# Prompt attention of a two-layer hybrid decoder: query tiles from the first to the last in place of from the last to the first

**Trace summary.** One profiled execution on the slowest core, in us unless ns is written; L12 is line 12 of the kernel. 1 busy time (PEld: TensorE's weight loads), 2 busy tenths in 40 slices (PEclk: granted clock), 3 DMA queues, 4 the chain that ended last, 5 costly groups with the idle time before them and its releaser, 6 DMA issues. The chain is left out here.

```text
span 3997.3 us, 83594 instructions
## 1 busy us (share of the span) xinstructions
PE 3829.7 (96%) x34223; PEld 3501.5 (88%) x34223; DVE 1992.2 (50%) x4483; ACT 1128.3 (28%) x2486; POOL 1692.7 (42%) x2284
## 2 busy tenths in 40 slices
PE   8998999989999999999999989999899999999998
PEld 8988788866699999999999877888666999999998
DVE  6587544457545414414556764444674454144153
ACT  3154233347731000000212532333477210000002
POOL 5633222136764434434355421222367644344342
PEclk9999899999999999999999988999999999999998
DMA  3254433220032131131332553332200411311313
GB/s 131 85 167 164 122 94 87 70 97 7 13 118 71 43 122 58 43 138 40 111 98 87 161 171 105 86 87 71 96 9 11 140 54 43 138 43 54 127 39 99
DMA packets 204334, 349.62 MB, mean 87 GB/s; under 512 B 73410, under 2 KB 138050, under 8 KB 203074
## 3 DMA queue, kind: packets, MB, share of 16 engines
q1 hardware_dynamic: 203954, 344.29, 27.8%
HBM read 253.03 MB, written 95.90 MB: 87 GB/s over the span
## 5 line engine op out<-in xcount | busy, mean ns | idle before, releaser
L2621 POOL CAST wr_hi<-wr_raw 128x256 fp32r<-128x256 f32 x584 | 262.5, 450 | 894.4 <-PE ps L2657 888.9
L2623 POOL TENSOR_TENSOR wr_lo<-wr_raw,wr_hi 128x256 fp32r<-128x256 f32 x584 | 548.8, 940 | 46.7
L2657 PE MATMUL ps<-xh,wr_hi 128*128 128x384 f32 x2064 | 453.8, 328 | 0.0
L2657 PE MATMUL ps<-xh,wr_lo 128*128 128x384 f32 x2064 | 453.2, 328 | 0.0
L2657 PE MATMUL ps<-xl,wr_hi 128*128 128x384 f32 x2064 | 453.1, 328 | 0.0
L1386 POOL TENSOR_TENSOR rc_CT<-rc_AT,rc_masks 128x256 f32<-128x256 f32 x192 | 135.7, 725 | 529.2 <-DVE rc_AT L1421 411.6
L2724 ACT ACTIVATE de_c<-de_c 128x1088 f32<-128x1088 f32 (+1 forms) x44 | 49.1, 1115 | 1098.2 <-DVE de_c L2834 1098.2
L2657 PEld LDWEIGHTS ps<-xh,wr_hi 128*128 128x128 f32 x2064 | 349.0, 188 | 0.3
L2657 PEld LDWEIGHTS ps<-xl,wr_hi 128*128 128x128 f32 x2064 | 349.1, 188 | 0.0
L2657 PEld LDWEIGHTS ps<-xh,wr_lo 128*128 128x128 f32 x2064 | 348.8, 188 | 0.0
L2657 PE MATMUL ps<-de_mixh,wr_hi 128*128 128x384 f32 (+1 forms) x1440 | 318.1, 329 | 8.1 <-DVE de_mixl L2759 8.1
(11 more groups left out here) (454 smaller groups left out, 7569.2 us busy)
## 6 DMA issues: line engine op xcount, KB each, us to landing
sa_kvp<-in_cache SPq DMA_DIRECT2D x128, 256.0 KB
scr_xres<-de_x SPq DMA_DIRECT2D x56, 544.0 KB, 2.7
de_x<-scr_xres SPq DMA_DIRECT2D x56, 544.0 KB, 3.6
wr_raw<-in_w_gate SPq DMA_DIRECT2D x42, 512.0 KB, 3.6
wr_raw<-in_w_up SPq DMA_DIRECT2D x42, 512.0 KB, 3.7
rc_arbk<-scr_arbk SPq DMA_DIRECT2D x32, 512.0 KB, 4.5
wr_raw<-in_w_down SPq DMA_DIRECT2D x32, 512.0 KB, 3.7
pr_raw<-in_w_rw SPq DMA_DIRECT2D x28, 512.0 KB, 4.5
```

Of the source, the lines that this page charges most:

```text
L2621: pool.tensor_copy(hi[:, k, :], raw[:, k, :]).then_inc(w_hi, 1)
L2623: pool.tensor_tensor(lo[:, k, :], raw[:, k, :], f32(hi[:, k, :]), ALU.subtract).then_inc(w_ready, 1)
L2657: m = pe.matmul(ps[:, (bank + b) * BANK:(bank + b) * BANK + cols], w[:, k, :], x[:, k, o:o + cols], start=(k == 0 and i == 0), stop=(k == ...
```

**Old kernel.**

- time, median of 3 (lowest to highest): 3997.45 us (3990.65 to 4006.49)
- profiled execution, its own time: 3999.1 us, span 3997.3 us
- TensorE matmul busy: 3829.7 us (96%)
- VectorE busy: 1992.2 us (50%)
- ScalarE busy: 1128.3 us (28%)
- GpSimd busy: 1692.7 us (42%)
- first mask of layer 0's mixing stage: 857.2 us
- first operation of the dense stage behind it: 1114.9 us

**Task.**

```python
def block(args):                       # one block of 128 queries, nb = 8 blocks
    q_blk, g_blk, bi = args
    s0 = bi * qb
    qpos = past_len + s0 + jnp.arange(qb)
    ...
    s_c = jnp.einsum('bqgrd,bcgd->bqgrc', qg, k_cmp) * scale
    p_c = masked_softmax(s_c, (cmp_end[None, :] <= qpos[:, None])[None, :, None, None, :])
    o_c = jnp.einsum('bqgrc,bcgd->bqgrd', p_c.astype(dt), v_cmp)
    imp = jnp.einsum('bqgrc,cs->bqgs', p_c, overlap)
    score = jnp.where(forced[None, :, None, :], 1e9, jnp.where(future[None, :, None, :], -1e9, imp))
    _, idx = lax.top_k(score, topk)
    ...
    p_s = masked_softmax(s_s, (kpos <= qpos[None, :, None, None])[:, :, :, None, :])
    o_s = jnp.einsum('bqgrk,bgqkd->bqgrd', p_s.astype(dt), gath[..., 1, :])
    ...
    p_w = masked_softmax(s_w, wmask[None, :, None, None, :])
    o_w = jnp.einsum('bqgrk,bkgd->bqgrd', p_w.astype(dt), win[:, :, 1])
    o = g[..., 0:1] * o_c + g[..., 1:2] * o_s + g[..., 2:3] * o_w
```

**Modification.** The order in which the query tiles are taken is turned round. All loops of the stage read it: the list of items, and the compressed branch of every engine.

```diff
 LAG = 5
-T_ORDER = tuple(range(SEQ // P - 1, -1, -1))
+T_ORDER = tuple(range(SEQ // P))
 COMPRESSED_STEPS = 7 * len(T_ORDER)
 OUTPUT_STEPS = (TT + 2) + 3 + 3 * TT + 2
```

**After the run.** New time over old: 1.0076, so slower.

| | before | after |
|---|---|---|
| time, median of 6 runs each (lowest to highest) | 3994.36 us (3989.29 to 4006.49) | 4027.36 us (4021.05 to 4039.78) |
| ratio, 95% interval | | 1.0076 [1.0063, 1.009] |
| profiled execution: span | 3997.3 us | 4030.3 us |
| TensorE matmul busy | 3829.7 us | 3849.8 us |

What follows compares the result with a forecast made beforehand. The prediction took TensorE as nearly full in the attention stages, busy 242.05 of 260 us in layer 0. Losses of 5, 3 and 2 us less 3 to 4 won back gave about 6.5 per layer: 3997.45 + 13 = 4010 us, range 3990 to 4030.

Steps and rivals of the forecast that it cites:

- It acts only in the two attention stages.: The change acts only inside the attention stages, one per layer; layer 0's lies between about 857 and 1115 us.
- The change removes and adds nothing, so only idle time can move.: Same work in another order, so a gain can only come from TensorE's 18 us of idle time per layer.
- One key tile holds TensorE for 1.1 us of an item, four for 4.5 us.: TensorE's transposes and value products per item, four of about 279 ns for each tile of 128 keys.
- A VectorE step that is longer than TensorE's stops TensorE beside small items.: Scores wait for the previous item's mask; one compressed VectorE step holds 749 or 1047 ns plus a chain of small operations.
- 5 us per layer for heavy steps, 3 for the start, 2 for the drain, 3 to 4 won back: 13 us in all.: Per layer: losses beside small items, in the starting wait and final drain, less gains at large items; about 6.5 us.
- 4010 us, range 3990 to 4030 us.: Whole-kernel forecast, 0.3% slower; chances: within 0.5% 0.6, slower by over 0.5% 0.32, faster by over 0.5% 0.08.
- The other side, a shorter fill and large items without waits at the back.: Strongest opposing case: a third of each layer's idle time goes, 12 us, giving 3985 us; no separate chance given.

**Why the sum fell short: the clock was not in it.**

The main cause: with the small tiles first, TensorE's granted clock falls to its lower level, 1.2 GHz, beside the small items, and the same matmuls take longer. In the two mixing stages TensorE was busy 20.6 us longer with the same 1994 matmuls in each, out of 32.9 us that the stages grew. Unread matmuls put into the waits of the changed kernel kept the clock at 0.98 of full speed in both stages and gave back 17.6 us (1.0076 to 1.0032 of the time before; with the intervals about 10 to 25 us), although they are additional work. The other 12.3 us of the two traces are idle time of TensorE, nearly all of it beside the small tiles.

The prediction point by point:

- *It acts only in the two attention stages.* Right: they grew by 13.55 and 19.39 us, and the whole kernel by 33.0.
- *The change removes and adds nothing, so only idle time can move.* This is the step that failed. The instructions were the same, 34223 matmuls, but their time was not: TensorE's busy time in the profiled executions rose from 3829.7 to 3849.8 us. The prediction's sum has no term for this, about 20 us. The step took the length of a matmul as fixed, while the rows of the kernel before already showed a granted clock of 0.73 over the first 20 us of the stage.
- *One key tile holds TensorE for 1.1 us of an item, four for 4.5 us.* About twice too long. The 279 ns are the length of one transpose from its start to its end, and transposes overlap: 456 of them kept TensorE busy for 66.6 us, 146 ns each, and the 456 value products for 67.6 us. By an estimate from these rows (two transposes and two value products) a key tile holds TensorE for about 0.6 us, so that VectorE's steps outlast a small item sooner than the prediction said.
- *A VectorE step that is longer than TensorE's stops TensorE beside small items.* Right as a mechanism. In the second layer VectorE made no mask for 3.5 us at the third tile, TensorE waited 1.53 us, and from 1.3 us later it ran 9.5 us at half the clock. The same tile took 31.1 us there and 28.2 us in the first layer, where the same wait was not followed by a fall. A run with nearly all output steps moved behind the small items gained only 3 us, within its uncertainty. It kept the waits of 0.92 and 0.97 us and the fall at the second tile of the first layer, where the compressed steps were enough to make them, and shortened the wait at the third tile to 1.05 us, with no fall behind it.
- *5 us per layer for heavy steps, 3 for the start, 2 for the drain, 3 to 4 won back: 13 us in all.* As a sum of idle time this is near what the traces show, 12.3 us, but by luck: only one of the four terms came as it was sized. Per layer, idle time beside tiles 1 to 3 grew by 5.8 us (5 were said). The first tile, with the start in it, was idle as long as before, 17.7 us in both layers together (3 per layer were said): in layer 0 TensorE waited three times, 5.9 us in all, for the masks of the first items, both before and after. The last tile and the drain behind it gained 0.5 us (2 were said). Tiles 4 to 6 won back 0.1 us (3 to 4 were said), because tile 4, still beside compressed steps, waited 3.45 and 5.03 us against 1.86 and 2.28 us before, which took up what tiles 5 and 6 won.
- *4010 us, range 3990 to 4030 us.* The way was right and 4027 us lies near the upper end; the forecast put the likeliest case within half a per cent, and the loss was 0.76%. The part that is missing, about 20 us, is the clock, for which the sum had no term; that the range still held the time is owed to its width.
- *The other side, a shorter fill and large items without waits at the back.* It did not come.

Where in the stage the clock costs the time was not as first thought. The low clock at the start looks largest: in layer 1 it lasted some 30 us after and 17 us before. But unread matmuls that brought the clock back early at the start alone left the time at 4026.23 us against 4027.36 (uncertainty about 8), and the same matmuls in the order of before changed nothing either (0.9996). The 12 unread matmuls per layer in the waits of the second and third tile brought about 17 us (uncertainty about 8). The traces give the start more: with all the unread matmuls the first tile of the two layers was 7.5 us shorter, out of 18.8 us for the stages, and with those at the start alone 7.2 us, in an execution 6 us below its median. So the falls behind the first tile are the larger part by times and traces alike, and the share of the start is not settled between nothing and about 7 us. That the low clock at the start costs less because TensorE waits there for VectorE anyway is argued from the 5.9 us above, not shown. With the largest tile put first and the rest from small to large, the start was as before, the clock fell for some 20 us per layer beside the small tiles instead, and the loss was 21 us. With only the smallest tile moved to the front of the order of before it was 14 us.

What sets a fall off is not settled. That the clock falls beside the small items is seen in three orders; that a wait of TensorE sets it off is not shown, since the same wait was followed by a fall in one layer and by none in the other, and with the output steps put off the clock fell once while TensorE was busy without a pause.

The Trainium skill says in "TensorE: Matmul & The Clock Gate", section "A second HAM failure mode: psum-queue depth-cycling", of another kernel that short idle times between groups of matmuls made the clock gate swing between its two levels, and that throughput was lost to that. The traces agree in part: a wait of 1.53 us, then 9.5 us at 0.50, in a stretch where TensorE was busy the whole time; the fall without a wait is not of this kind.

Open: what the remaining 13 us are made of. With all the unread matmuls in place the clock was as high as before, and the kernel was still 1.0032 of before. In that execution TensorE's idle time in the two stages was 34.1 us, as before (34.6), but the unread matmuls held it for 22.4 us: they filled the waits and did not shorten them. No run took the waits away, so how much of the 13 us are waits and how much the unread matmuls is not shown.

**What to carry to other kernels.**

Moving work without changing it can change what TensorE's matmuls cost: compare TensorE's busy time for the same instruction count, not only its idle time, and read the granted clock in windows of 10 us. Background work on VectorE that TensorE waits for is best put beside large items, which hide more of it: here the idle time beside tiles 1 to 3 grew by 5.8 us per layer when the compressed steps came beside them, and the clock fell to half for several us at a time. Where such waits can't be removed, matmuls that nobody reads, placed in them, can be cheaper than the slow clock; here 29 per layer won back 17.6 us of 33, and the 17 at the start alone nothing that the times could show.

**What the runs showed of the hardware.**

In the changed kernel a wait of TensorE as short as 1.53 us was followed by 9.5 us at the lower clock, and the same wait in the other layer by none. In the kernel before, a wait of 1.29 us between larger items left the clock at full speed:

```profile
903.88 0.92 PE L2092 MATMUL ps<-kwT,qT 64*128 64x384 f32 x4 [1.29 <-DVE at_low L2186]
...
900.00:920.00 20.00, 18.71 (x178) 14.02 (x177) 15.43 (x50) 14.76 (x38) 13.08 (x18) 1.00 0.01 2
```

TensorE could also be nearly always busy and stay slow: with the changed order it was busy for 9.27 of the 11 us from 869 to 880 us at a granted clock of 0.50, while in the order of before it was busy for 8.74 of the same 11 us at 0.99. With most output steps put off until after the small tiles, the clock even fell while TensorE had no wait at all: in the second layer it was busy for the whole of the 20 us from 2876 to 2896 us, and the granted clock was 1.00 from 2882 to 2884 us and 0.53 from 2885 to 2896 us. The busy share alone does not tell the clock.
